# A hybrid decoder step: page numbers held in registers, and another order of the side products between projections

**Profiler page.** One profiled execution on the slowest core, in us unless ns is written; L12 is line 12 of the kernel. 1 busy time (PEld: TensorE's weight loads), 2 busy tenths in 40 slices (PEclk: granted clock), 3 DMA queues, 4 the chain that ended last, 5 costly groups with the idle time before them and its releaser, 6 DMA issues.

```text
span 601.3 us, 12132 instructions
## 1 busy us (share of the span) xinstructions
PE 570.2 (95%) x4478; PEld 467.8 (78%) x4478; DVE 401.3 (67%) x931; ACT 278.0 (46%) x606; POOL 151.4 (25%) x196
## 2 busy tenths in 40 slices
PE   4999999988989999999999998999999999999996
PEld 1488775765766887776776768998999999998785
DVE  1454126968879456878856754888676787857864
ACT  6242246143231445756657543545636354533443
POOL 1226450260350545654644430000000000000230
PEclk9899999999999999999999998999999999999998
DMA  9991731421452264001202205530524325084003
GB/s 317 384 353 25 271 144 53 139 82 41 144 158 73 76 186 134 2 2 53 90 2 63 80 6 137 167 100 15 157 55 141 71 66 146 3 301 161 1 20 131
DMA packets 52427, 68.40 MB, mean 114 GB/s; under 512 B 5089, under 2 KB 34969, under 8 KB 52208
## 3 DMA queue, kind: packets, MB, share of 16 engines
q1 hardware_dynamic: 49600, 56.59, 30.8%
q10 hardware_dynamic: 1952, 6.60, 3.0%
q0 software_dynamic: 816, 4.43, 1.8%
HBM read 63.02 MB, written 6.66 MB: 116 GB/s over the span
## 4 chain that ended last, share of the span: by engine, by line
PE 49%; DVE 14%; ACT 4%; issue 3%; POOL 1%; DVEq 0%; ACTq 0%; POOLq 0%
PE psum L1258 8%; PE psum L1319 6%; PE psum L1579 5%; PE psum L1547 5%; PE psum L1502 5%; PE psum L1038 4%; PE psum L1039 3%; PE psum L1040 3%; DVE tab L2469 2%; PE psum L1417 2%; DVE w_lo L2144 2%; DVE w_lo L2148 1%; PE psum L1172 1%; PE psum L1623 1%; DVE w_lo L2154 1%
## 5 line engine op out<-in xcount | busy, mean ns | idle before, releaser
L948 POOL TENSOR_TENSOR w_lo<-stage,w_hi 128x1024 fp32r<-128x1024 f32 (+2 forms) x22 | 44.3, 2012 | 103.0 <-ACT w_hi L1725 103.0
L1725 ACT ACTIVATE w_hi<-stage 128x1024 fp32r<-128x1024 f32 (+2 forms) x38 | 37.0, 974 | 71.1 <-PE psum L1040 34.7
L1038 PE MATMUL psum<-w_hi,hT_hi 128*128 128x512 f32 (+3 forms) x192 | 68.7, 358 | 0.7 <-DVE rope_b L2201 0.4
L1040 PE MATMUL psum<-w_lo,hT_hi 128*128 128x512 f32 (+3 forms) x192 | 66.4, 346 | 0.0
L1039 PE MATMUL psum<-w_hi,hT_lo 128*128 128x512 f32 (+3 forms) x192 | 66.3, 345 | 0.0
L1029 POOL TENSOR_TENSOR y<-y,final_g 128x512 f32<-128x512 f32 (+1 forms) x5 | 7.8, 1582 | 212.5 <-ACT merged L2021 212.5
L1898 ACT ACTIVATE prob<-psum,softmax_stats 128x384 f32<-128x384 f32 (+2 forms) x96 | 49.4, 527 | 7.8 <-DVE softmax_stats L2346 7.7
L1009 POOL TENSOR_SCALAR prob<-prob,softmax_stats,gates 128x384 f32<-128x384 f32 (+2 forms) x64 | 38.7, 620 | 24.1 <-DVE softmax_stats L2393 24.0
L1038 PEld LDWEIGHTS psum<-w_hi,hT_hi 128*128 128x128 f32 x192 | 36.4, 190 | 9.8 <-issue 5.1
L2346 DVE CUSTOM_DVE_ANT_0 psum<-psum,tab 128x128 f32<-128x128 f32 (+5 forms) x78 | 34.5, 489 | 12.0 <-PE psum L1502 8.0
L1040 PEld LDWEIGHTS psum<-w_lo,hT_hi 128*128 128x128 f32 x192 | 36.4, 190 | 4.3
(11 more groups left out here) (393 smaller groups left out, 1534.0 us busy)
## 6 DMA issues: line engine op xcount, KB each, us to landing
stage<-in_w_in SPq DMA_DIRECT2D x10, 1024.0 KB, 6.0
stage<-in_w_ada SPq DMA_DIRECT2D x8, 1024.0 KB, 10.0
stage<-in_w_in SPq DMA_DIRECT2D x10, 512.0 KB, 6.7
tab<-in_w_in SPq DMA_DIRECT2D x4, 1024.0 KB, 5.3
staging<-in_x_prompt ACTq DMA_DIRECT2D x4, 512.0 KB, 5.5
cached<-in_cache_nsa_kv SPq DMA_DIRECT2D x32, 64.0 KB, 2.3
stage<-in_cache_nsa_kv SPq DMA_DIRECT2D x16, 128.0 KB, 2.2
stage<-in_state_nsa_win_kv SPq DMA_DIRECT2D x2, 1024.0 KB, 6.6
```

Of the source, the lines that this page charges most:

```text
L948: last = pool.tensor_tensor(dst, src, hi.bitcast(F32), ALU.subtract)
L1038: mm(out, left[0], right[0], start=first, stop=False, skip_group_check=True)
L1040: return mm(out, left[0], right[1], start=False, stop=last, skip_group_check=True)
L1725: last = A(dst, src, ACT.Copy)
```

**Starting point.**

| what | before |
|---|---|
| time, median of 3 runs | 604.53 us (602.59 to 605.29) |
| profiled execution: its time, its span | 603.14 us, 601.3 us |
| mean granted TensorE clock | 0.988 |
| TensorE busy (share of the span) | 570.2 us (95%) |
| VectorE busy | 401.3 us (67%) |
| ScalarE busy | 278.0 us (46%) |
| GpSimd busy | 151.4 us (25%) |
| TensorE's idle times that ended with a DMA | 6.6 us and 0.6 us, both within the first 9 us |
| SyncE, issue of 16 cached reads from 93.44 us and from 150.24 us | 20.73 us and 20.17 us |

**Reference program.**

```python
def layer(x, c, ...):
    h, gate_ada = ada_norm(x, c, norm_g, w_ada, b_ada)          # silu(c) @ w_ada: "modulation" products
    f, nsa_rows, win_rows, dsa_rows, idx_rows = in_projection(h, w_in, pos)   # one product, columns cut up
    # compressed keys and values: blocks of 32 rows -> silu(flat @ w1) @ w2   ("hid", then "ck" / "cv")
    ck = compress(nsa_all[:, :, 0], cmp_pe[0], cmp_w1[0], cmp_w2[0])
    cv = compress(nsa_all[:, :, 1], cmp_pe[1], cmp_w1[1], cmp_w2[1])
    # NSA: compressed, selected and sliding-window branches, mixed by gates
    o_n = nsa_attend(...)
    # DSA: an indexer scores all keys, top-k keys of each query are attended to
    score = einsum('bths,bth->bts', relu(dots), idx_w)
    _, sel = lax.top_k(score, topk)                             # topk = 128 (prompt), 65 (samples)
    o_d = softmax over the selected keys @ their values
    u_n, u_d = (o_n * silu(z_n)) @ w_up_nsa, (o_d * silu(z_d)) @ w_up_dsa
    return x + gate_ada * ((g_n * u_n + g_d * u_d) @ w_out)

def gather_pages(pool, page_table):                             # the samples' caches, two pages each
    return pool[page_table].reshape(...)
```

**Patch.** The list of side products is reordered in three places: in jobs 3 and 4 the samples' turned queries ("qs") go behind the compression's first product ("hid") and the modulation product that follows it; in job 5 the two selection products and the two gate rows, which stood in pairs, are spread between other entries. The engine that moves an entry out does not change. The page number of each page is read into a register once and kept there, and no longer for each use.

```diff
@@ def _plan_aux():
     queries(3, ROT, range(2, 4))
-    for kind, n, e in (("qs", ROT, "v"), ("hid", 0, "a"), ("mod", (4, 1), "a"), ("ck", 0, "v"), ("modT", (4, 1), "v")):
+    for kind, n, e in (("hid", 0, "a"), ("mod", (4, 1), "a"), ("qs", ROT, "v"), ("ck", 0, "v"), ("modT", (4, 1), "v")):
         add(3, kind, n, e)
     queries(4, DSAQ, range(2))
     for n in range(4):
         add(4, "raw", (1, n), "av"[n % 2])
     queries(4, DSAQ, range(2, 4))
-    for kind, n, e in (("qs", DSAQ, "v"), ("hid", 1, "a"), ("mod", (5, 0), "a"), ("cvp", 0, "v"), ("cvs", 0, "a"),
+    for kind, n, e in (("hid", 1, "a"), ("mod", (5, 0), "a"), ("qs", DSAQ, "v"), ("cvp", 0, "v"), ("cvs", 0, "a"),
                        ("modT", (5, 0), "v")):
         add(4, kind, n, e)
-    for kind, n, e in (("mod", (5, 1), "a"), ("selx", 0, "a"), ("selx", 1, "a"), ("modT", (5, 1), "v"),
-                       ("grow", 0, "v"), ("grow", 1, "v"), ("k", WIN, "a"), ("kn", WIN, "v")):
+    for kind, n, e in (("selx", 0, "a"), ("mod", (5, 1), "a"), ("selx", 1, "a"), ("grow", 0, "v"),
+                       ("k", WIN, "a"), ("modT", (5, 1), "v"), ("grow", 1, "v"), ("kn", WIN, "v")):
         add(5, kind, n, e)
@@ def _(sp):
             def page(i):
-                return sp.value_load(pages[0:1, i:i + 1], min_val=0, max_val=a["cache_nsa_kv"].shape[1] - 1)
+                if i not in page_of:
+                    page_of[i] = sp.value_load(pages[0:1, i:i + 1], min_val=0, max_val=a["cache_nsa_kv"].shape[1] - 1)
+                return page_of[i]
```

**After the run.** The edit cost 2.8% of the run time.

The changed kernel takes 622.09 us (median of 4 runs, 620.72 to 623.16) where the kernel before takes 604.1 us (4 runs): 18.0 us slower, a ratio of 1.0282, 95% interval 1.0255 to 1.0308. The profiled execution took 623.16 us with a span of 621.4 us.

A forecast was written before the change was run, and what follows sets the result against it. The prediction took TensorE, busy 95% of the span, to bound the kernel. It summed 604.5 + 8.9 + 6.9 - 0.4 = 619.9 and predicted 620 us, between 616 and 625, with a chance of 0.92 for slower.

The forecast's parts named there:

- the lower clock: TensorE's clock might be granted lower after two stalls of over 6 us; nothing added, range left wider upwards.
- Job 3, forecast 8.9 us: VectorE's copy of the turned queries starts 10.0 us later; its read freeing job 4's banks comes about 8.9 us late.
- Job 4, forecast 6.9 us: VectorE's copy starts 10.9 us later; the 3.97 us gap before its read absorbs part, leaving about 6.9 us.
- Page numbers in registers, forecast 0: Shortens the 20.2 us in which SyncE issues sixteen cache reads; nothing on TensorE waits for them, so 0.
- the spread of job 5, forecast 0.4 us: Selection products and gate rows spread out remove small waits, an estimated gain of 0.4 us.
- The other side, 603.4 us: Both delays absorbed before TensorE needs the banks; two hidden turns of 0.33 us and the 0.4 remain; faster: chance 0.04.

**Why the prediction was right.**

The forecast was 620 us, slower; measured were 622.09 us, 18.0 us more than before, where the forecast's terms had added 15.4. Most of the difference is one term that was put at nothing, the lower clock (2.35 us), for which the range had been left wider upwards. The main cause is the one it named: in jobs 3 and 4 of the input projection the samples' turned queries were moved behind the compression's first product and a modulation product, VectorE has to copy them before its next entry, and its top-k rounds stand in that next entry. VectorE then idles 10.25 and 11.22 us where it did rounds before, does them afterwards, and reads the job's results out of the banks late, so that TensorE stops twice, for 7.33 and 7.28 us.

- **That the wait on VectorE costs, and not the move on TensorE:** shown. With TensorE's new order kept and only the rounds put ahead of VectorE's wait, the kernel took 603.2 us, 0.9961 (0.9943 to 0.9978) of before. With the queries put back and all else of the change kept it took 603.78 us.
- **Job 3, forecast 8.9 us:** VectorE's read of the job's results came 9.0 us late, net of the 1.57 us by which this execution lay behind before the reordering. The forecast took the copy's new place (149.1; measured 150.84 less 1.57, 149.3) and subtracted the one gap that could absorb, 1.13 us. Moved alone, job 3's queries cost 7.9 us (ratio 1.0144, 1.0108 to 1.018), and its read came 9.1 us late.
- **Job 4, forecast 6.9 us:** the read of this job's results came another 7.1 us late. Here the 3.97 us for which VectorE used to wait for ScalarE absorbed part of the delay. Moved alone, job 4's queries cost 8.75 us (1.0152, 1.0118 to 1.0186), with the read 7.1 us late and another 2.9 us lost between it and the attention.
- **The lower clock, for which the forecast added nothing:** this is the term that was mis-sized. Behind the second stall the granted clock was 0.50, the 1.2 GHz level, for at least 6 us, and the samples' product and first piece of job 5 took 6.70 us where the kernel before took 4.07. Of these 2.6 us, 2.35 are left between job 4's read and the attention. With TensorE kept busy in that stall by products that nothing uses, the clock stayed at 1.00, the stretch took 4.12 us, and the kernel 618.68 us (1.0209 of before, 1.0192 to 1.0226). The Trainium skill, "TensorE: Matmul & The Clock Gate", section "What's actually happening", says of the clock that "the default state is throttled, and activity releases the throttle". The trace agrees, with 0.50 behind 7.28 us of idling and 1.00 where the idling was filled. Behind the first stall the same clock cost nothing: from job 3's read to the first side product of job 4 it took 7.83 us, and 7.84 before, since VectorE's reads and GpSimd's work on them set the pace there. How much the clock takes is not fixed by the stall: with job 4's queries moved alone the same piece took 5.46 us behind a stall of 7.30 us, and the clock fell once more later, with no stall in front; why stays open.
- **Page numbers in registers, forecast 0; the spread of job 5, forecast 0.4 us:** both together gained 0.24% at the most likely (0.9976, 0.9955 to 0.9996, with the queries put back). The issue of sixteen cache reads fell from 20.17 to 12.21 us, and no wait of TensorE ended with them before or after. In the stretch that holds the spread the traces show 0.1 to 0.2 us. Which of the two brought the remaining part, or whether it is there, stays open.
- **The other side, 603.4 us if both delays were absorbed before TensorE needs the banks:** it did not come about, but with the rounds ahead of the wait it does: that kernel took 603.2 us where the kernel before took 605.79 beside it, 2.6 us less (1.3 to 3.5 by the interval), against the 1.1 us less of the forecast. That 603.2 lies so near to 603.4 is chance, since the two start from different times of the kernel before. The turns hidden behind the modulation product were worth little: in job 3 the compression's first product started 0.13 us earlier and not 0.33, because it now itself waits 0.63 us for the last copy of the cached rows.

The Trainium skill gives the queues of ScalarE, VectorE and GpSimd as strict FIFO ("TensorE: Matmul & The Clock Gate", the table at its head). The trace agrees: VectorE stood 10.25 us in front of a copy with eight rounds behind it that needed nothing from TensorE; with those rounds ahead of the wait the idle time was 0.22 us.

**What to carry to other kernels.**

When one list orders several engines, moving an entry on the busiest engine moves it in every other engine's walk too: look up what each of them does directly behind its new wait, and count that work as delayed by the whole move, less the gaps that follow. Work that needs nothing from the awaited product belongs ahead of the wait; here putting it there turned a loss of 2.8% into a gain of 0.4% (0.2 to 0.6). When a forecast has TensorE idle for several microseconds, look at what follows the stall: if TensorE sets the pace there, add the cost of the lower clock from rows (here 2.35 us behind one stall of 7.28 us), and if another engine does, add nothing (here behind the other, of 7.33 us).

**What the runs showed of the hardware.**

Reading a page number from SBUF into a register cost SyncE 0.5 to 0.6 us each: sixteen cache reads with it took 20.17 us to issue and without it 12.21 us, another sixteen 20.73 and 11.51 us. Filling an idle time of TensorE with 28 products that nothing uses kept the granted clock at 1.00 and made the kernel faster than leaving it idle, 1.0209 of before against 1.0282. Behind stalls of the same length (7.28 and 7.30 us) the clock stayed at 0.50 for 5 to 6 us after TensorE was back at work in one execution (to about 228 us) and for about 3 us in another (to about 217 us), so one trace does not give the cost for the next.
